# Two-layer hybrid block on one core: the transposed block inverse by its own product, a third pass for 16 small columns, and moved steps

## What was changed

In the projection, the small weights' high and low parts become two operands of 16 columns, and the small columns are made by three passes per block and half where there were two; the addition of the two halves on VectorE is gone. In the chain, the transposes Y and ScalarE's copies of VT are gone for levels 2 to 32; each X forms a second product, T1 by VT, and VectorE subtracts it from VT after it has updated V. On VectorE the two `sd` products move from behind level 64 to before level 32, `nt` and `qkd` from before level 32 to behind it, and `og` from before `y` to behind `yz`. GpSimd makes `vb` at the head of the chain (before: between two of its masks), and copies the attention bias once an iteration.

```diff
-        ws, ws_both = sb("ws", [P, KC, SMALL]), sb("ws_both", [P, KC, 2 * SMALL], F32R)
-        ws_hi, ws_lo = ws_both[:, :, 0:SMALL], ws_both[:, :, SMALL:]
+        ws, ws_hi, ws_lo = sb("ws", [P, KC * SMALL]), sb("ws_hi", [P, KC * SMALL], F32R), sb("ws_lo", [P, KC * SMALL], F32R)
...
                 def decays_front():
                     dve.wait_ge(small_done, 2)
-                    turned = S[:, 0:NT * 2 * SMALL].rearrange("p (t c) -> p t c", t=NT)
-                    dve.tensor_copy(small_out[:], turned[:, :, SMALL:]).then_inc(small_read, 1)
+                    dve.tensor_copy(small_out[:].rearrange("p t c -> p (t c)"), S[:, 0:NT * SMALL]).then_inc(small_read, 1)
                     dve.wait_ge(small_read, 2)
-                    dve.tensor_tensor(small_out[:], turned[:, :, 0:SMALL], small_out[:], ALU.add).then_inc(small_read, 1)
-                    dve.wait_ge(small_read, 3)
...
                     for k in range(KC):
-                        for p, (a, b) in enumerate(((ws_both[:, k, :], hT_hi), (ws_hi[:, k, :], hT_lo))):
+                        for p, (a, b) in enumerate(((ws_lo, hT_hi), (ws_hi, hT_lo), (ws_hi, hT_hi))):
                             for hf in range(2):
...
# GpSimd
+                        scalF.wait(g, "vb", i)
+                        tensG.wait_last(g, "vn", i)
+                        poolG.done("vb", g.tensor_tensor(heads(VBT[:], GH), heads(VB[:, 0:256], GH), per(PT[:, PBE:PBE + GH], GH, 64), ALU.mult))
...
                         for m, b in enumerate(LEVELS):
                             tensG.wait_last(g, f"T{b}", n)
-                            if m == 3:
-                                tensG.wait_last(g, "vn", n)
-                                poolF.done("vbt", g.tensor_tensor(heads(VBT[:], GH), heads(VB[:, 0:256], GH), per(PT[:, PBE:PBE + GH], GH, 64), ALU.mult))
                             poolF.done(f"nm{m}", g.tensor_tensor(NM[:, m], NTR[:], over(MSK[:, 2 + m, :], GH), ALU.mult))
+                        vectF.wait(g, "swab", n)
+                        poolF.done("bias", copy(g, bias[:], BR[:], zero))
...
# ScalarE
                     def product(b):
-                        if b > 2:
-                            tensG.wait(a, f"Y{b // 2}", i)
-                            if b == 4:
-                                tensG.wait_last(a, "vn", i)
-                            scalG.done(f"VT{b // 2}", a.copy(VT[:].rearrange("p h t -> p (h t)"), bank(7)))
                         tensG.wait(a, f"T{b}", i)
...
                         tensF.wait(a, "tr2", n)
-                        poolF.wait_last(a, "vbt", n)
+                        poolG.wait_last(a, "vb", n)
                         tensF.wait_last(a, "stn", n)
                         scalF.done("vb", a.copy(VB[:], bank(2)))
...
# VectorE
                             vectG.done(f"V{b}", tt(flat(V), flat(V0 if b == 2 else V), bank(6), ALU.subtract))
-                        else:
-                            vectG.done("VT64", tt(flat(VT), flat(VT), bank(7), ALU.subtract))
+                        vectG.done(f"VT{b}", tt(flat(VT), flat(VT0 if b == 2 else VT), bank(7), ALU.subtract))
...
                         scalF.wait(v, "L", n)
+                        tensF.wait(v, "sc", n)
+                        for g in range(2):
+                            vectF.done(f"sd{g}", tt(SD[:, 4 * g:4 * g + 4], DEC[:, 4 * g:4 * g + 4],
+                                                    over(PS[:, 0, P * g:P * g + P], 4), ALU.mult))
+                    level(32)
+                    if front:
+
                         tensF.wait(v, "qk", n)
...
                                                 by_parity(DEC[:, SH:NH]), ALU.mult))
-                    level(32)
-                    if front:
                         vectF.wait(v, "nt", n)
...
-                        scalF.wait(v, "L", n)
-                        tensF.wait(v, "sc", n)
-                        for g in range(2):
-                            vectF.done(f"sd{g}", tt(SD[:, 4 * g:4 * g + 4], DEC[:, 4 * g:4 * g + 4],
-                                                    over(PS[:, 0, P * g:P * g + P], 4), ALU.mult))
...
-                        scalG.wait(v, "oexp", i)
-                        vectG.done("og", tt(heads(OG[:], GH), heads(PS[:, 6, 0:256], GH), per(orr[:], GH, 64), ALU.mult))
                     if front:
                         tensF.wait(v, "y", n)
...
                         vectF.done("yz", tt(Y[:], Y[:], Z[:], ALU.mult))
                     if chain:
+                        scalG.wait(v, "oexp", i)
+                        vectG.done("og", tt(heads(OG[:], GH), heads(PS[:, 6, 0:256], GH), per(orr[:], GH, 64), ALU.mult))
...
# TensorE
                             vectG.wait(pe, f"V{b // 2}", i)
-                            for h in range(GH):
-                                x = pe.transpose(PS[:, 7, h * P:(h + 1) * P], V[:, h], C["ident"][:])
-                            tensG.done(f"Y{b // 2}", x)
                         poolF.wait(pe, f"nm{LEVELS.index(b)}", i)
...
+                        else:
+                            vectG.wait(pe, f"VT{b // 2}", i)
                         vt = VT0 if b == 2 else VT
                         for h in range(GH):
                             if b < 64:
-                                x = mm(PS[:, 6, h * P:(h + 1) * P], vt[:, h], T1[:, h])
-                            else:
-                                x = mm(PS[:, 7, h * P:(h + 1) * P], T1[:, h], vt[:, h])
+                                mm(PS[:, 6, h * P:(h + 1) * P], vt[:, h], T1[:, h])
+                            x = mm(PS[:, 7, h * P:(h + 1) * P], T1[:, h], vt[:, h])
                         tensG.done(f"X{b}", x)
```

More of the change, by code:

```diff
@@ L1474, in layer2_projections @@
         par = sb("par", [P, CONV, 5])
-        ws, ws_both = sb("ws", [P, KC, SMALL]), sb("ws_both", [P, KC, 2 * SMALL], F32R)
-        ws_hi, ws_lo = ws_both[:, :, 0:SMALL], ws_both[:, :, SMALL:]
+        ws, ws_hi, ws_lo = sb("ws", [P, KC * SMALL]), sb("ws_hi", [P, KC * SMALL], F32R), sb("ws_lo", [P, KC * SMALL], F32R)
         S = ctx.enter_context(nc.psum_tensor("p2_small", [P, T], F32))
         DP = [ctx.enter_context(nc.psum_tensor(f"dc_ps{s}", [P, NT, NH], F32)) for s in range(2)]
-        small_T = sb("small_T", [2 * SMALL, T])
+        small_T = sb("small_T", [SMALL, T])
         x, t = sb("dc_x", [P, NT, NH]), sb("dc_t", [P, NT, NH])
@@ L1520, in _ @@
                 sp.dma_start(par[:], conv_par).then_inc(par_here, 16)
-                sp.dma_start(ws[:].rearrange("p k c -> p (k c)"), w_small).then_inc(par_here, 16)
+                sp.dma_start(ws[:], w_small).then_inc(par_here, 16)
                 sp.dma_start(rows[:], rows_in.to_broadcast([P, ROW["end"]])).then_inc(par_here, 16)
@@ L1542, in keep_rows @@
                 def keep_rows():
-                    sp.wait_ge(small_read, 4)
+                    sp.wait_ge(small_read, 3)
                     sp.dma_start(acs_rows.rearrange("t (h p) -> h t p", h=NH),
@@ L1552, in _ @@
                 act.wait_ge(par_here, 48)
-                act.copy(ws_hi, ws[:]).then_inc(ws_hi_done, 1)
+                act.copy(ws_hi[:], ws[:]).then_inc(ws_hi_done, 1)
                 def body(kind, c, k, i):
@@ L1600, in _ @@
                 dve.wait_ge(ws_hi_done, 1)
-                dve.tensor_tensor(ws_lo, ws[:], ws_hi.bitcast(F32), ALU.subtract).then_inc(prepared, 1)
+                dve.tensor_tensor(ws_lo[:], ws[:], ws_hi[:].bitcast(F32), ALU.subtract).then_inc(prepared, 1)
                 dve.wait_ge(par_here, 48)
@@ L1606, in small_columns @@
                     dve.wait_ge(small_done, 1)
-                    dve.tensor_copy(small_T[:], S[0:2 * SMALL, :]).then_inc(small_read, 1)
+                    dve.tensor_copy(small_T[:], S[0:SMALL, :]).then_inc(small_read, 1)
                 def body(kind, c, k, i):
@@ L1667, in small_columns @@
                     for k in range(KC):
-                        for p, (a, b) in enumerate(((ws_both[:, k, :], hT_hi), (ws_hi[:, k, :], hT_lo))):
+                        for p, (a, b) in enumerate(((ws_lo, hT_hi), (ws_hi, hT_lo), (ws_hi, hT_hi))):
                             for hf in range(2):
-                                mm = weights_pass(pe, S[0:a.shape[-1], hf * HALF:(hf + 1) * HALF], a,
-                                                  b[:, k, hf * HALF:(hf + 1) * HALF], k == 0 and p == 0, k == KC - 1 and p == 1)
+                                mm = weights_pass(pe, S[0:SMALL, hf * HALF:(hf + 1) * HALF], a[:, k * SMALL:(k + 1) * SMALL],
+                                                  b[:, k, hf * HALF:(hf + 1) * HALF], k == 0 and p == 0, k == KC - 1 and p == 2)
                     mm.then_inc(small_done, 1)
@@ L1696, in turn_small @@
                     for n in range(NT):
-                        mm = pe.transpose(S[:, n * 2 * SMALL:(n + 1) * 2 * SMALL], small_T[:, n * P:(n + 1) * P], C["ident"][0:2 * SMALL, 0:2 * SMALL])
```

(25 more changed lines are left out.)

## The program it belongs to

```python
def gdn_mixer(qkv, z, b, a, conv_w, dt_bias, a_log, norm_w):   # 4 heads of 64, chunks of 64 rows
    ...
    beta = jax.nn.sigmoid(b)
    g = -jnp.exp(a_log) * jax.nn.softplus(a + dt_bias)
    ...
    strict = jnp.tril(jnp.einsum('bhcid,bhcjd->bhcij', kbeta, kc) * decay, -1)
    rhs = jnp.concatenate([vc * betac[..., None], kbeta * jnp.exp(gc)[..., None]], axis=-1)
    sol = lax.linalg.triangular_solve(strict, rhs, left_side=True, lower=True, unit_diagonal=True)
    u, w = jnp.split(sol, [GDN_HEAD_V], axis=-1)
    qk = jnp.einsum('bhcid,bhcjd->bhcij', qc, kc) * decay
    def step(state, inp): ...          # v_new = u - w @ state; o = q @ state + qk @ v_new; state decays and grows
```

## Baseline

| | before |
|---|---|
| median of 3 runs (lowest to highest) | 2502.51 us (2499.8 to 2503.39) |
| the profiled execution: time / span | 2499.8 us / 2498.0 us |
| TensorE matmul busy | 2369.3 us (95%) |
| VectorE busy | 1506.1 us (60%) |
| ScalarE busy | 1114.5 us (45%) |
| GpSimd busy | 347.6 us (14%) |
| mean granted TensorE clock | 0.987 |
| one iteration of the mixers (1552 to 1590 us): TensorE / VectorE / ScalarE / GpSimd busy | 34.70 / 27.14 / 18.70 / 16.54 us of 38 |

### Profiler output for the unedited kernel

One profiled execution on the slowest core, in us unless ns is written; L12 is line 12 of the kernel. 1 busy time (PEld: TensorE's weight loads), 2 busy tenths in 40 slices (PEclk: granted clock), 3 DMA queues, 4 the chain that ended last, 5 costly groups with the idle time before them and its releaser, 6 DMA issues. The chain is left out here.

```text
span 2498.0 us, 33605 instructions
## 1 busy us (share of the span) xinstructions
PE 2369.3 (95%) x11568; PEld 1962.8 (79%) x11568; DVE 1506.1 (60%) x2096; ACT 1114.5 (45%) x1998; POOL 347.6 (14%) x361
## 2 busy tenths in 40 slices
PE   7999999999899999999999889987999999999997
PEld 6888888877778877787887778876877888888886
DVE  4657566665665546564551377775578677776556
ACT  4867677677443321242222255454333333323444
POOL 0423333333100000000000145442000000000000
PEclk9999999999999999999999899999999999999999
DMA  3111111110132264422223422211324434437764
GB/s 134 43 34 61 35 44 51 56 39 26 59 135 101 97 231 164 148 110 75 92 87 140 127 64 63 63 38 43 125 103 165 160 143 164 163 139 262 237 187 169
DMA packets 102886, 273.37 MB, mean 109 GB/s; under 512 B 9372, under 2 KB 35452, under 8 KB 98300
## 3 DMA queue, kind: packets, MB, share of 16 engines
q1 hardware_dynamic: 102780, 272.01, 31.5%
HBM read 196.16 MB, written 75.81 MB: 109 GB/s over the span
## 5 line engine op out<-in xcount | busy, mean ns | idle before, releaser
L52 PE MATMUL psG<-h_hi,w_hi 128*128 128x512 f32 x1056 | 262.6, 397 | 11.3 <-PEq L309 4.4
L52 PE MATMUL psG<-h_hi,w_lo 128*128 128x512 f32 x1056 | 257.8, 392 | 0.0
L52 PE MATMUL psG<-h_lo,w_hi 128*128 128x512 f32 x1056 | 257.5, 391 | 0.0
L52 PEld LDWEIGHTS psG<-h_hi,w_hi 128*128 128x128 f32 x1056 | 200.2, 192 | 55.4 <-issue 13.6
L82 DVE TENSOR_TENSOR w_lo<-w_raw,w_hi 128x1024 fp32r<-128x1024 f32 x82 | 104.8, 1280 | 223.5 <-ACT w_hi L77 223.1
L52 PEld LDWEIGHTS psG<-h_lo,w_hi 128*128 128x128 f32 x1056 | 198.6, 189 | 41.6
L52 PEld LDWEIGHTS psG<-h_hi,w_lo 128*128 128x128 f32 x1056 | 198.0, 188 | 41.3
L77 ACT CAST w_hi<-w_raw 128x1024 fp32r<-128x1024 f32 x84 | 88.0, 1048 | 146.7 <-PE psG L52 67.7
L366 POOL TENSOR_TENSOR sb_later_lo<-sb_later,sb_later_hi 128x512 fp32r<-128x512 f32 (+3 forms) x80 | 90.7, 1133 | 169.5 <-ACT sb_later_hi L395 169.5
L1831 POOL MEMSET m_k_prev<- 128x128 f32 x1 | 0.2, 204 | 770.1 <-POOLq L1517 770.1
L530 DVE SCALAR_TENSOR_TENSOR sb_sp<-psA,sb_tmp 128x128 f32<-128x128 f32 (+2 forms) x96 | 53.4, 556 | 73.5 <-ACT sb_tmp L384 72.8
(11 more groups left out here) (573 smaller groups left out, 5757.7 us busy)
## 6 DMA issues: line engine op xcount, KB each, us to landing
w_raw<-in_units SPq DMA_DIRECT2D x120, 512.0 KB, 4.1
w_raw<-hidden_blocks SPq DMA_DIRECT2D x77, 256.0 KB, 2.9
merge_gates<-features_T SPq DMA_DIRECT2D x12, 1024.0 KB, 7.3
merge_gates<-merge_gates SPq DMA_DIRECT2D x12, 1024.0 KB, 4.8
features<-p_res SPq DMA_DIRECT2D x24, 512.0 KB, 2.9
w_spare<-in_units SPq DMA_DIRECT2D x22, 512.0 KB, 4.2
hidden_blocks<-features_T SPq DMA_DIRECT2D x11, 1024.0 KB, 3.9
down_sums<-w_spare SPq DMA_DIRECT2D x22, 512.0 KB, 3.4
```

Source lines behind the costliest of these rows:

```text
L52: return pe.matmul(out, lhs, rhs, start=first, stop=last, skip_group_check=True)
```

## Measured

The edit cost 1.3% of the run time.

The changed kernel takes 2535.03 us (median of 4 runs, 2533.88 to 2540.16); the kernel before took 2502.95 us (4 runs, 2499.8 to 2504.26). The ratio is 1.0134, with a 95% interval of 1.0116 to 1.0151: 32 us slower. The forecast was 2519.5 us with a range up to 2530 us, so the direction was right and the size was not.

A forecast was written before the change was run, and what follows sets the result against it. TensorE was taken to set the time, busy 33 to 35 of some 37.4 us per mixer iteration. Terms 3.8 + 22 - 6.8 = +19 us, lowered to +17, gave 2519.5 us, 80% range 2509 to 2530.

The forecast's parts named there:

- the prediction's sum: Whole kernel: 3.8 + 22 - 6.8 = +19 us, stated as +17 because other idle spots may swallow a little.
- The small columns: 16 further passes, +3.8 us.: Ahead of the loop, TensorE busiest: 16 added passes of 512 columns, at most 0.24 us each, about +3.8 us.
- The levels: four transposes out and four products in, +0.55 us a level, less the longer product of level 2.: Inversion chain: 0.42 us goes, 0.97 us comes per level; 2.75 us an iteration, 22 us over eight, less 6.8 us absorbed.
- an earlier V of level 32: Moved `sd` lets V of level 32 start some 0.3 us earlier, taken to cancel the later `qkd` ahead of X64.
- The longer product of level 2 disappears in a wait that is there anyway.: Level 2: the longer X2 (0.97 us) hides in TensorE's 1.95 us wait in seven iterations, -6.8 us.
- a reduction: Level 2: VectorE's update of V stands behind this step, which waits for ScalarE's squares, not for X; TensorE waits 1.95 us.
- The moved og frees yz earlier, but ScalarE's list reaches the squares no sooner.: Before V of level 2: moving `og` lets `yz` go earlier without bringing the squares forward; no time was put on it.
- VectorE's further subtractions hide behind TensorE's product T: In the levels: five further subtractions, 0.68 us each, come behind V while TensorE does T, so should mostly hide.

## Review

### Why the prediction was wrong in size

The main cause of the 32 us is two additions of about the same size in the mixers, and the prediction had only one. TensorE's extra products, with `nt` and `qkd` moved behind level 32, make the levels of the inversion longer, 1.91 us in a steady iteration. And GpSimd's longer list, together with the later `og`, makes V of level 2 (VectorE's subtraction, which the next product T waits for) later, by 1.32 us in a steady iteration and by 4.2 us in the first. In the trace that is 15.6 us for the levels (14.0 with a front beside them, 1.6 in the last tile), 15.5 us for V of level 2 (11.3 and 4.2), and 3.7 us for the small columns. The first two sum to 31.1 us of mixers. With GpSimd's vb product and VectorE's `og` both back in their old places, and all else changed, the kernel took 2522.2 us: 12.9 us less than the changed kernel, and 18.6 us over the kernel before, measured beside it (2503.5 us); the prediction's sum had +19.

**The small columns: 16 further passes, +3.8 us.** The trace has 48 passes where there were 32, and they take 11.02 us where they took 7.30: 3.7 us. The size fits; it was not run alone.

**The levels: four transposes out and four products in, +0.55 us a level, less the longer product of level 2.** The prediction came to 22 - 6.8 = 15.2 us, and the stretches from V of level 2 to level 64 grew by 15.6 us. But the terms moved, so that the agreement is in part luck. With the second product alone, on the old kernel, these levels grew by 1.41 us an iteration, where the prediction's terms give 1.78; in the changed order they grow by 1.91 us, because `nt` and `qkd`, which now stand behind VectorE's two subtractions, hold a product ahead of that of level 64 (TensorE waits 0.50 us for `qkd`). The prediction had set this delay against an earlier V of level 32 and called them even. With the transposes put back they were: V of level 32 came 0.3 us earlier, level 64 took 0.3 us more, and the levels took 23.21 us as in the old kernel. With the second product in they were not (0.5 us).

**The longer product of level 2 disappears in a wait that is there anyway.** This held in the old order: with the second product alone the kernel took 2511.7 us, 8.2 us more than before, and the stretch that holds this product did not grow. In the changed kernel the product starts late, behind a wait of 0.82 us for `og`, but still ends before the squares let V start; the wait that hides it is a longer one. With vb alone put back it was no longer hidden: V waited 0.86 us for this product. The step in front of V, which the prediction calls a reduction, is a multiply and an add on the two sums of the squares; that ScalarE's squares hold it is right.

**"The moved og frees yz earlier, but ScalarE's list reaches the squares no sooner."** This is the step that failed. ScalarE's list reached the squares later, since its copy of vb waits for GpSimd's vb product, and `og`, behind `yz`, became the release of the product of level 2. In the changed kernel the copy of vb waits 1.28 us in a steady iteration and 4.69 us in the first, and TensorE waits 0.82 us for `og`. The prediction looked only at what came free, not at what else waits for the moved instruction.

**GpSimd's list had no term at all.** It gained a copy of 1.89 us each iteration, and vb moved from a place where it waited for TensorE to one where ScalarE waits for it. Without the bias copy the kernel took 2523.8 us, 11.2 us less. With vb and `og` both back in their old places and the copy still there, it took 2522.2 us, 12.9 us less. With vb back alone it took 2531.9 us, about 3 us less, because the copy then fell on `yz` and the product of level 2 went on waiting for `og` (1.80 us); the first iteration gained 5.7 us, but 3.3 us went in the last tile, where TensorE's clock was 0.50 for 8 us after it had waited 2.65 us for `og`. So the copy is harmful through its place: it costs this much where ScalarE's copy waits for vb or TensorE waits for `og` behind it.

**The parts do not add.** With the transposes back, all else changed, the kernel took 2509.9 us: 25 us less than the changed kernel, where the second product on the old kernel costs only 8.2 us. The prediction let VectorE's further subtractions hide behind TensorE's product T; beside T they do, but the masks that GpSimd must finish before the copy and vb then start 1.31 us before the end of level 64, where with the transposes back they start 2.35 us before it. And the product of level 2, half as long, then has room for a wait of 1.39 us for `og`. This is read from the traces; no run changed the subtraction alone. The price of one part depends on the others being there.

**A behaviour behind the collisions.** `yz`, a VectorE instruction with two inputs in SBUF, grows when GpSimd works beside it: it took 0.69 us alone and 1.73 us when it began inside the bias copy (1.89 us), and then ended 0.55 us after the copy. In all eight traces, wherever a GpSimd instruction was still at work when it began, it ended 0.55 us after that instruction, whether that one took 0.4, 0.6 or 1.89 us. The addition just before it, with one input in PSUM, took 0.69 us in the changed kernel though it began inside the copy. The Trainium skill, page "SBUF — State Buffer", section "Who interferes with whom", says that a VectorE instruction with two SBUF inputs contends with a GpSimd instruction that reads SBUF. The Trainium skill, page "SBUF — State Buffer", section "Summary: rules for kernel authors", says that of two such instructions the one that issues second "fully blocks" until the first finishes. These rows agree with both.

### What to carry to other kernels

When a change moves an instruction, list everything that waits for it, on every engine, and not only what it lets go earlier: here a move on VectorE and one on GpSimd each became something that the same step waits for. An engine that is busy 14% of the whole time (here GpSimd: 17 of 37.5 us in an iteration of the mixers) can set the period, if its list runs just ahead of something that another engine reads in order. Where two waits stand side by side in front of one step, undoing one shows little (3 us here, against 12.9 for both); take both away before calling either innocent.

### What the runs showed of the hardware that was not expected

A VectorE multiply and add on two elements per partition, with one SBUF input, took 0.15 us in a steady iteration with vb put back and 0.99 us in one of the kernel before. In all eight traces, where GpSimd was at work on an instruction of 0.6 us or more when it began, it ended 0.02 to 0.03 us after the last one begun before it: it took 0.99 us when a copy of 1.04 us had begun 0.08 us before it, 0.36 us when one of 0.62 us had begun 0.28 us before it. Which of the two it was depended on a change elsewhere and was worth 0.6 us an iteration. After 6 us in which TensorE was busy for 0.13 us, its granted clock was 0.50 for the next 2 us, and the eight weight loads behind the 6 us wait of the first iteration took 1.78 us instead of 0.97 us.
